# Five places for the scan states, one product with a zero state left out, another pacing of the norm rows, and modulation chunks in pairs

### Which function is being tuned?

```python
def _layer(x, cond, lw, h0, lat):
    mod = (jax.nn.silu(cond) @ w_mod + b_mod)[:, None, :]
    sh1, sc1, g1, sh2, sc2, g2 = jnp.split(mod, 6, axis=-1)
    h = _rms(x) * (1 + sc1) + sh1
    proj = h @ w_in                        # q, k, v | fourier | ssm x, B, C | z | dt | gmlp | gates
    ...
    y_f, s_f = _ssd(xs, dt[:, :, 0], A[0], bm, cm, h0[:, 0])
    y_b, s_b = _ssd(jnp.flip(xs, 1), jnp.flip(dt[:, :, 1], 1), A[1], jnp.flip(bm, 1), jnp.flip(cm, 1), h0[:, 1])
    ...
    merged = jnp.sum(gates * jnp.einsum('blkw,kwd->blkd', br, w_branch), axis=2)
    x = x + g1 * (merged @ w_out)
    h2 = _rms(x) * (1 + sc2) + sh2
    x = x + g2 * (jnp.square(jax.nn.relu(h2 @ w_ff1)) @ w_ff2)

def _ssd(x, dt, A, B, C, h0):              # chunks of 128 tokens; the state is 128 x 512
    ...
    def step(s, inp):
        st, dec = inp
        return s * dec[..., None, None] + st, s
    final, s_in = lax.scan(step, h0, (chunk_states, chunk_decay))
    y_off = jnp.einsum('bcihn,bchpn,bcih->bcihp', C, s_in, jnp.exp(a_cum))
    return (y_diag + y_off).reshape(b, L, h, p), final
```

### What was edited?

Steps of the scan use five places instead of three, and the cached backward state has a place of its own, loaded early. The first backward step no longer multiplies the zero state: it copies the chunk's state and multiplies y by z, with no product on TensorE. Steps of a norm are no longer placed by equal division, but by a table (`ROOM`) of what each tile leaves VectorE; `norm_sum` and `norm_spread` share fixed banks 6 and 7, and dense tiles around them turn through six banks instead of seven. Outside the start, modulation chunks are issued two in a row.

```diff
+ROOM = {"x": 2.05, "t2": 2.05, "h1": 2.1, "u": 2.9}
+def normed(a, blocks_a, b, blocks_b):
+    parts = []
+    due = []
+    rows = []
+    room = 0.0
+    for kind, blocks in ((a, blocks_a), (b, blocks_b)):
+        part = []
+        for k, blk, g in by_group(kind, blocks):
+            if kind == b:
+                while any(st[1] == g for st in rows):
+                    part.append(rows.pop(0))
+            part.append((k, blk, g))
+            if rows:
+                room += ROOM[kind] * (1.0 if g < 2 else 0.45)
+            else:
+                room = 0.0
+            while rows and room > 0.0:
+                room -= 0.76 if rows[0][1] < 2 else 0.42
+                part.append(rows.pop(0))
+            for d in due:
+                d[0] -= 1
+            while due and due[0][0] == 0:
+                st = due.pop(0)[1]
+                part.append(st)
+                if st[0] == "spread":
+                    rows += [("ap", st[1], fc) for fc in range(16)]
+            if kind == a and blk == blocks[-1]:
+                part.append(("flush",))
+                due += [[2, ("norm", g)], [3, ("spread", g)]]
+        parts.append(part)
+    return parts
...
         while nm < len(mods) and done >= total * 0.56 * nm / len(mods):
-            out.append(("mod",) + mods[nm])
-            nm += 1
+            out.extend(("mod",) + m for m in mods[nm:nm + 2])
+            nm += 2
...
-        Sb = [A(127 + 2 * i, [512], F32) for i in range(3)]
+        Sb = [A(kb, [512], F32) for kb in (127, 129, 131, 82, 84)]
+        Sback = A(80, [512], F32)
...
+                B06 = (0, 1, 2, 3, 4, 5)
+                NBANK = {GORD[0]: 7, GORD[1]: 6, GORD[2]: 7}
...
-                    o = take(key, B07)
+                    o = put(key, NBANK[g])
...
                             c = NT - 1 - i
+                            if i == 0:
+                                continue
                             o = take(("bo", l, i), (0, 1, 2))
...
-                                if (pi, s_) in ((2, 1), (6, 0)):
-                                    mod(l, 5, 2 * p + pi // 6)
+                                if (pi, s_) == (5, 0):
+                                    mod(l, 5, 2 * p)
+                                    mod(l, 5, 2 * p + 1)
...
-                            if c >= 2:
-                                w.wait_ge(*at("sb", l, c - 2))
-                            if c >= 4 and c % 2 == 0:
-                                w.wait_ge(*at("ns", l, 0, c - 3))
+                            if c >= 4:
+                                w.wait_ge(*at("sb", l, c - 4))
+                            if c >= 6 and c % 2 == 0:
+                                w.wait_ge(*at("ns", l, 0, c - 5))
...
-                            if i > 0:
-                                w.wait_ge(*at("bb", l, i - 1))
-                            if i == 0:
-                                w.wait_ge(*at("sb", l, 9))
-                            stored = {1: (0, 9), 3: (1, 8), 6: (1, 6), 8: (1, 4)}
+                            w.wait_ge(*(at("sb", l, i + 6) if i < 4 else at("bb", l, max(i - 4, 1))))
+                            stored = {0: (0, 5), 2: (0, 7), 4: (0, 9), 6: (1, 8), 8: (1, 6)}
...
-                            tt(v8(So), v8(Si), bc_mid(E[:, 5, c, :], 64), ALU.mult, ("S_mul", l, i))
-                            own()
+                            if i > 0:
+                                w.wait_ge(*at("S", l, 1, i))
+                                tt(v8(So), v8(Sback if i == 2 else Sb[i % 5]), bc_mid(E[:, 5, c, :], 64), ALU.mult)
+                                own()
...
+                            if i == 0:
+                                own()
+                                cp(r4(So), back, *end)
+                                tt(r4(yzs[0]), yv, r4(ztok[:, c, :]), ALU.mult, ("yz", l, 0))
+                                continue
...
-                            if i == 1:
-                                w.wait_ge(*at("bb", l, 0))
-                                w.wait_ge(*at("S_mul", l, 0))
-                                load(Sb[2], h0d[l, 1], cnt["state_in"], ("S", l, 1, 2))
```

More of the change, by code:

```diff
@@ L142, in spread, with by_group @@
     return [items[len(items) * i // n:len(items) * (i + 1) // n] for i in range(n)]
[L145 to L160, removed]
+ROOM = {"x": 2.05, "t2": 2.05, "h1": 2.1, "u": 2.9}
+def by_group(kind, blocks):
+    return [(kind, b, g) for g in GORD for b in blocks]
+def normed(a, blocks_a, b, blocks_b):
[28 more added lines that the diff above has]
+        parts.append(part)
+    assert not due and not rows
+    return parts
 def order_scan(l):
@@ L451, in build @@
         SEM = {n: sem(n) for n in ("matmul_done", "scalar_done", "vector_done", "pool_done", "consts_in", "layer_consts_in", "gmlp_consts_in", "gmlp_rows_in", "wv_in", "wq_in",
-                                   "rope_in", "wz_in", "masks_in", "gssm_in", "state_in", "keys_in", "keys_ctx_in")}
-        SEM |= {(n, i): sem("%s%d" % (n, i)) for n, k in (("ring_in", NRING), ("x_in", 16), ("mod_in", 14), ("m_in", 16), ("x_out", 3), ("state_out", 3), ("fill_out", 4),
+                                   "rope_in", "wz_in", "masks_in", "gssm_in", "state_in", "state_back_in", "keys_in", "keys_ctx_in")}
+        SEM |= {(n, i): sem("%s%d" % (n, i)) for n, k in (("ring_in", NRING), ("x_in", 16), ("mod_in", 14), ("m_in", 16), ("x_out", 3), ("state_out", 5), ("fill_out", 4),
                                                         ("acc_out", 3), ("acc_in", 3), ("y_add", 16), ("nk_out", 4), ("nv_out", 4), ("vd_out", 4), ("qk_out", 4), ("q_in", 4)) for i in range(k)}
@@ L474, in mods_proj @@
             m = m[:len(m) - (26 if l == 0 else 16)]
+            places = [("x", b) for b in range(6 if l == 0 else 8)]
             if l == 0:
[L476 to L479, removed]
+                places = [("q", i) for i in (2, 5, 8)] + [("z", i) for i in (3, 7)] + places
+            return dict(zip(places, [m[i:i + 2] for i in range(0, len(m), 2)]))
         def parts_ff(l):
@@ L486, in parts_ff @@
                 early = [(1, s, kc) for s in (0, 1, 2) for kc in range(16)][max(0, 13 * q - 4):13 * q + 9] if l == 0 else []
+                early = [early[i:i + 2] for i in range(0, len(early), 2)]
                 if q == 0:
                     out.append((("head",), []))
-                out += list(zip(pairs, spread(early, len(pairs))))
+                out += [(p, [m for two in ms for m in two]) for p, ms in zip(pairs, spread(early, len(pairs)))]
                 down = [("down", q, i, i + (4 if l == 0 and q == 3 else 8)) for i in range(4 if l == 0 and q == 3 else 8)]
@@ L496, in steps_u @@
         def steps_u(l):
-            return groups("u", range(4), 1 if l else None, False)
+            return normed("t2", TAIL[3:], "u", range(4))[1] if l else by_group("u", range(4))
         def steps_out():
-            return [("x", b, g) for b in XORD[:NXS] for g in GORD] + groups("x", XORD[NXS:], None, True)
+            return [("x", b, g) for b in XORD[:NXS] for g in GORD] + normed("x", XORD[NXS:], "h1", HEAD)[0]
         def steps_head():
-            return groups("h1", HEAD, 1, False)
+            return normed("x", XORD[NXS:], "h1", HEAD)[1]
         def steps_tail():
-            return [("t2", b, g) for b in TAIL[:3] for g in GORD] + groups("t2", TAIL[3:], None, True)
+            return [("t2", b, g) for b in TAIL[:3] for g in GORD] + normed("t2", TAIL[3:], "u", range(4))[0]
         def weights(l):
@@ L553, in weights @@
                 out.append(("pow", "q", l, t))
-                if ("q", i) in mp:
-                    mod((l,) + mp["q", i])
+                for m in mp.get(("q", i), ()):
+                    mod((l,) + m)
                 if i == 3:
@@ L558, in weights @@
             for i in range(NT):
-                if ("z", i) in mp:
-                    mod((l,) + mp["z", i])
+                for m in mp.get(("z", i), ()):
+                    mod((l,) + m)
             for i, b in enumerate((4, 5, 6, 7, 0, 1, 2, 3)):
@@ L565, in weights @@
                         use("wx", l, b)
-                    if ("x", i, g) in mp:
-                        mod((l,) + mp["x", i, g])
+                        for m in mp.get(("x", i), ()):
+                            mod((l,) + m)
             for st in order_scan(l):
@@ L600, in weights @@
                 mods = [(l, 5, kc) for kc in (2 * p, 2 * p + 1)] if k == 0 else []
-                for name in names[:2] + tuple(("wm",) + m for m in mods) + names[2:]:
+                for name in names + tuple(("wm",) + m for m in mods):
                     need(*name)
                 if k == 0:
-                    for name in (names[0], ("wb",) + late, ("wm",) + mods[0], names[1], ("wm",) + mods[1]):
+                    for name in (names[0], ("wb",) + late, ("wm",) + mods[0], ("wm",) + mods[1], names[1]):
                         use(*name)
@@ L841, in norm_spread @@
                     key = ("nb", l, which, g)
```

(98 more changed lines are left out.)

### What did one profiled run look like?

One profiled execution on the slowest core, in us unless ns is written; L12 is line 12 of the kernel. 1 busy time (PEld: TensorE's weight loads), 2 busy tenths in 40 slices (PEclk: granted clock), 3 DMA queues, 4 the chain that ended last, 5 costly groups with the idle time before them and its releaser, 6 DMA issues.

```text
span 4802.3 us, 89030 instructions; the slowest of 8 cores (4787.4 to 4802.3 us)
## 1 busy us (share of the span) xinstructions
PE 4541.7 (95%) x31248; PEld 2867.5 (60%) x31248; DVE 2619.6 (55%) x5356; ACT 1596.5 (33%) x3270; POOL 906.3 (19%) x1358
## 2 busy tenths in 40 slices
PE   1799899999999999999999989999999999999999
PEld 0354455666655776767655445556665567777776
DVE  1456656665546455454665566566654654646363
ACT  1234433332215222222243353333322432222222
POOL 1121200000100333333103111000010014141404
PEclk9899999999999999999999999999999999999999
DMA  9876833346684988889775655333478359494948
GB/s 197 140 127 117 199 65 61 63 75 149 113 207 82 150 134 139 137 136 143 166 186 101 111 135 119 64 56 70 99 148 202 94 92 148 76 152 73 153 74 125
DMA packets 266306, 585.56 MB, mean 122 GB/s; under 512 B 43792, under 2 KB 137488, under 8 KB 265616
## 3 DMA queue, kind: packets, MB, share of 16 engines
q0 software_dynamic: 176000, 459.35, 57.6%
q1 hardware_dynamic: 89872, 120.52, 8.0%
HBM read 818.05 MB, written 129.76 MB: 197 GB/s over the span
## 4 chain that ended last, share of the span: by engine, by line
PE 86%; DMA 5%; DVE 5%; issue 2%; ACT 1%; another core or an unknown queue 1%; POOL 0%; SPq 0%; DVEq 0%; ACTq 0%; POOLq 0%
PE psum L1294 37%; PE psum L1100 17%; PE psum L825 13%; PE psum L1095 5%; PE psum L881 4%; DVE arena L1719 3%; PE psum L964 1%; PE psum L1126 1%; DMA arena<-wm 1%; PE psum L1138 1%; DVE arena L1725 1%; DMA arena<-xin 1%; ACT arena L1305 1%; PE psum L811 1%; PE psum L1018 1%
## 5 line engine op out<-in xcount | busy, mean ns | idle before, releaser
L1294 PE MATMUL psum<-arena 128*128 128x320 f16 x13216 | 1806.4, 299 | 6.3 <-DVE arena L1719 2.2
L1294 PEld LDWEIGHTS psum<-arena 128*128 128x128 f16 x13216 | 1286.2, 98 | 526.8 <-issue 30.5
L1719 DVE TENSOR_TENSOR arena<-arena 128x1024 f16<-128x1024 f16 (+11 forms) x2105 | 1066.8, 526 | 270.0 <-ACT arena L1305 97.7
L1100 PE MATMUL psum<-arena 128*128 128x320 f16 x6720 | 1013.4, 300 | 10.3 <-DVE arena L1719 10.0
L1725 DVE SCALAR_TENSOR_TENSOR arena<-psum,arena 128x320 f32<-128x320 f32 (+3 forms) x924 | 452.1, 501 | 918.0 <-ACT arena L1305 521.5
L1100 PEld LDWEIGHTS psum<-arena 128*128 128x128 f16 x6720 | 638.8, 98 | 307.2 <-issue 66.6
L1305 ACT ACTIVATE arena<-psum,arena 128x512 bf16<-128x512 f32 (+4 forms) x928 | 489.6, 557 | 945.1 <-PE psum L1294 567.6
L1305 ACT ACTIVATE arena<-psum 128x320 f32<-128x320 f32 (+6 forms) x846 | 396.9, 472 | 1026.4 <-PE psum L1294 457.0
L1305 ACT ACTIVATE arena<-arena 128x320 f16<-128x320 f32 (+8 forms) x902 | 496.8, 569 | 642.5 <-DVE arena L1719 298.6
L825 PE MATMUL psum<-arena 128*128 128x512 f16 (+1 forms) x3648 | 679.0, 348 | 3.2 <-ACT arena L1305 2.4
L825 PEld LDWEIGHTS psum<-arena 128*128 128x128 f16 x3648 | 360.3, 100 | 315.0 <-issue 17.2
(11 more groups left out here) (98 smaller groups left out, 1936.2 us busy)
## 6 DMA issues: line engine op xcount, KB each, us to landing
arena<-w POOLq DMA_DIRECT2D x256, 512.0 KB, 8.3
arena<-wm POOLq DMA_DIRECT2D x192, 512.0 KB, 8.6
arena<-wg POOLq DMA_DIRECT2D x128, 512.0 KB, 5.6
y<-arena POOLq DMA_DIRECT2D x256, 160.0 KB, 8.9
xs<-arena POOLq DMA_DIRECT2D x192, 160.0 KB, 9.4
arena<-xin SPq DMA_DIRECT2D x32, 640.0 KB, 32.6
arena<-xs SPq DMA_DIRECT2D x32, 640.0 KB, 22.7
arena<-dftA POOLq DMA_DIRECT2D x32, 512.0 KB, 7.5
```

Of the source, the lines that this page charges most:

```text
L1100: ins = pe.matmul(o[:, 0:SUBS], lhsT=wt(kc), rhs=rhs(kc), start=first and kc == 0, stop=kc == 7, skip_group_check=True)
L1294: ins = pe.matmul(o[:, 0:SUBS], lhsT=wt(kc), rhs=rhs(kc), start=first and kc == 0, stop=kc == 7, skip_group_check=True)
L1719: dve.tensor_tensor(out=o, in0=a, in1=b, op=op).then_inc(vc.sem, vc.tick(*keys))
```

### What were the times without the change?

| what | value |
|---|---|
| time, median of 3 runs | 4809.29 us |
| the profiled execution: its time, and the span of its slowest core | 4803.8 us, 4802.3 us |
| TensorE (PE) busy | 4541.7 us, 95% |
| VectorE (DVE), ScalarE (ACT), GpSimd (POOL) busy | 55%, 33%, 19% |
| share of TensorE in the chain that ended last | 86% |
| granted clock, mean of core 0 | 0.986 |
| granted clock from 2860 to 2900 us, and from 3780 to 3820 us | 0.87, 0.91 |

### Faster or slower?

Run time went up by 0.96%.

The changed kernel takes 4856.33 us (median of 4 runs, 4849.23 the lowest), against 4806.73 to 4809.29 us before: a ratio of 1.0096, 95% interval 1.0066 to 1.0125. It is slower by some 46 us, and outside the predicted range of 4762 to 4803 us.

What follows compares the result with a forecast made beforehand. TensorE, busy for 95% of the span, was taken to set the time by its work plus waits. Gains of 9 + 2 + 5 + 10 + 2 + 6 = 34 us less 8 us gave net 26 us: 4783 us, from 4762 to 4803 us.

Steps and rivals of the forecast that it cites:

- a saving of 0.11 us: Modulation chunks: a new pair moves the next product by 0.55 us, where two single chunks cost 0.66 us.
- strongest way to the other side: Pairs delay weights in the ring where DMA is full, six banks cause eviction waits: 15 us each against half the gains, 4822 us.
- 9 + 2 us: Backward scan: about 9 us off TensorE's 13.3 us of waits for the state cast, perhaps 2 us off later transposes.
- 5 us by the clock: Backward scan stretches of layers 0 and 1, clock 0.88 and 0.87: fewer gaps give back half of both losses, 5 us.
- 10 + 2 us: Norms: pacing rows by VectorE's room removes about 10 us of 14.6 us of TensorE waits; 2 us return by the clock.
- the price of six banks: Part of 8 us taken back for dense tiles turning through six banks and pairs wanting two ring slots at once.
- The 2 us by the clock: Norms: 2 us come back by the clock, which is 0.91 near 3800 us.
- The pairs, forecast at 6 us: About 56 new modulation chunk pairs (19 in projections, 21 in the scan, 16 in the gates) save 6 us.
- 34 us of gains: Whole kernel: scan 9 + 2, clock 5, norms 10 + 2 and pairs 6 give 34 us.
- 8 us of costs: Taken back from the gains for dense tiles turning through six banks and pairs that want two ring slots at once.

### Why was the prediction wrong?

The forecast was 4783 us, 26 us faster; the kernel takes 4856 us, a ratio of 1.0096 (1.0066 to 1.0125).

**The main cause was not in the sum at all.** In the last eight units of each layer's gate stage the change puts the branch weights ahead of the two modulation chunks in the order in which the six-slot ring is filled. Each slot is refilled in strict order once the load six places earlier is used up, and in the new order the two chunks stand behind the branch weights, which are used up last, in the middle of the following unit. So four loads of 512 KB, two chunks and the next unit's two gate weights, are issued at once, after GpSimd, which issues them, has sat for 12.21 us. The chunks arrive late (12.0 us of waits in layer 0's units, 0.5 before), and the next unit's gate weights, behind them in the same burst, arrive late (a median of 12.0 us from issue to landing, 6.9 with the old load order), so VectorE stalls (8.02 us in the unit shown) and the branch products wait for the banks it should free (15.5 us, 1.0 before). A unit takes 25.76 us instead of 20.43, over the five units measured. With only the load order put back and the pairs kept, the kernel took 4798.9 us at the lowest, ratio 0.9978 (0.9910 to 1.0047); with only the changed gate units on the old kernel, 4854.71 us, ratio 1.0085 (1.0042 to 1.0128). How the loss divides between late chunks and late gate weights was not tried apart.

The step that failed: I counted each pair in the gates as a saving of 0.11 us on TensorE and looked only at what the pair does there. The change also moved the branch weights in the load list, and the sum has no term for that: it was put at nothing without a reason. Its net cost is what the stretches with the gate stage lost on core 0: 26.4 us in layer 0 (809.1 to 835.5) and 27.1 us in layer 1 (343.0 to 370.1). In the strongest way to the other side I did name weights delayed in the ring, but by pairs, in the scan stage where DMA was full. It happened in units where the DMA engines had been busy 62% to 65% of the time (1190 to 1310 us), and with the change were busy 48% to 51%: the release of slots set when the loads went out, not the bandwidth. What the new order does buy is one wait for branch weights in each layer, 9.8 us in the two together, which the changed kernel no longer has; I priced neither it nor what stood against it.

That a late load stops an engine's later, unrelated work is seen in the trace: VectorE's eviction at 1224.44 us ran right behind the weight sum at 1223.84 us that had waited 8.02 us, though TensorE's last branch product before it had ended at 1219.89 us. The Trainium skill, page "TensorE: Matmul & The Clock Gate", section "Architectural detail: the array is 16× 32×32, not 1× 128×128", says that ScalarE and VectorE take their queues strictly in order; for VectorE the trace agrees.

**The backward scan, forecast at 9 + 2 us and 5 us by the clock.** The waits for the state were the right place, at too large a size. The products that need the cast state wait 8.6 us instead of 13.3: 4.7 us, the first step's wait and the longest one of 4.0 us. The transposes still wait 4.7 us, as before, so those 2 us did not come. In layer 0 the low clock only moved along: 0.88 from 500 to 540 us before, 0.87 from 535 to 575 us after. In layer 1 it was 0.87 and then 1.00 in two stretches of 40 us from 2860 us on before, 0.91 and then 0.96 from 2880 us on after, which loses as much. So the 5 us by the clock did not come. The scan stretch of core 0 is 2.0 us shorter (133.4 to 131.4), where I had about 8 us for a layer. Even these 2 us are near what the stretch varies by: the old scan took 136.2 us in the kernel with only the gate units changed, the new one 130.1 and 132.7 us in two other kernels.

**The norms, forecast at 10 + 2 us less the price of six banks.** This step failed too. The waits went from three long ones for the spread (8.4 us, the longest 4.0) to six short ones (11.1 us, the longest 2.6), the sums went from 6.2 to 5.1 us, and dense tiles now wait 7.2 us for evictions where they had 2.4. The wait was spread out, not removed: 14.6 us before, 16.2 after (a kernel with the old norms had 12.8, so 2 us either way say little). The 2 us by the clock are seen: with the old load order and the new norms it was 0.96 from 3780 to 3820 us, where it had been 0.91. With the old load order and the old norms the ratio to before was 0.9967 (0.9930 to 1.0003), with the old load order and the new norms 0.9978 (0.9910 to 1.0047), so the new norms move the time by nothing that is measured. (The second of these kernels also keeps the pairs in the gate units.)

**The pairs, forecast at 6 us.** In the gate units, with the loads in the old order, a unit became 0.21 us shorter with one pair (20.22 us instead of 20.43), where I had 0.11. In layer 0's projections, from 185 to 500 us, the chunks waited 7.2 us for their weights with the old load order, instead of 4.4 before (10.8 us in the changed kernel's own trace). That this is because pairs ask for two slots at once is argued and was not tried apart.

Without the new load order, the rest of the change, for which I had 34 us of gains and 8 us of costs, can't be told from zero by its interval: ratio 0.9978 (0.9910 to 1.0047). One execution of each kernel lies apart (4835.72 and 4850.98 us); the other four took 4798.9 to 4804.6 us against 4805.55 to 4813.68 us for the other nine of the kernel before, 7 us less in the mean. So a gain of some 7 us is likely, and the forecast of 26 us was too large even without the load order.

### What carries over to other kernels?

When a change touches the order in which a ring is filled, write down for each load which earlier load must be used up first, and at which step that happens; one load that is released late holds back everything behind it. A row that says "TensorE waits for VectorE" is only the last link: look in the timeline at what VectorE itself waited for. Look also at how a wait is divided after a change: at the norms here three long waits came back as six short ones, with a sum that was no smaller.

### What did the runs show that I had not expected?

The DMA queues were not full, taken over a unit, where the loss arose. This is the DMA view of the changed kernel, core 6, 1160 to 1330 us, in 40 slices of 4.25 us: the busy share in tenths, and the rate.

```profile
DMA  9979999941019990007983007992019990009980
GB/s 204 267 195 268 338 282 179 212 86 19 0 10 171 206 166 8 0 4 114 202 177 62 0 4 119 208 187 45 4 8 178 210 161 2 0 10 188 209 153 1
...
arena<-wg POOLq DMA_DIRECT2D x13, 512.0 KB, 12.0
arena<-wm POOLq DMA_DIRECT2D x12, 512.0 KB, 7.2
```

With the load order put back (core 0) the same view reads:

```profile
DMA  9999998079193974929468491856919396392999
...
arena<-wm POOLq DMA_DIRECT2D x14, 512.0 KB, 6.9
arena<-wg POOLq DMA_DIRECT2D x12, 512.0 KB, 6.9
```

In the changed kernel the queues fall to 0 to 10 GB/s for two or three slices of every six, then run full with four loads together, and a gate weight's median from issue to landing is 12.0 us instead of 6.9. Idle queues and late weights stand side by side. The granted clock of the gate units was also lower where TensorE waited: 0.87 from 1190 to 1230 us in the changed kernel, 1.00 in the kernel before, so a part of the 5.3 us of a unit may be clock and not wait in that first stretch; from 1270 to 1310 us, at 1.00, TensorE is busy for 32.63 of 40 us, and the kernel before for all 40.
